# Sample attention in a two-layer hybrid decoder step: probabilities as the stationary operand, value pages streamed on four column groups

**Profiler page.** One profiled execution on the slowest core, in us unless ns is written; L12 is line 12 of the kernel. 1 busy time (PEld: TensorE's weight loads), 2 busy tenths in 40 slices (PEclk: granted clock), 3 DMA queues, 4 the chain that ended last, 5 costly groups with the idle time before them and its releaser, 6 DMA issues.

```text
span 2148.2 us, 29828 instructions
## 1 busy us (share of the span) xinstructions
PE 1991.8 (93%) x11316; PEld 1674.8 (78%) x11318; DVE 708.9 (33%) x1872; ACT 385.1 (18%) x741; POOL 230.2 (11%) x413
## 2 busy tenths in 40 slices
PE   6999988799999999998999989799999999999974
PEld 4787654688888888887777664687999999999973
DVE  5895982310340100012673992341000000000015
ACT  5212343111100000001311443220100100011013
POOL 1223310100000133200222000010000000000110
PEclk8999999699999999999899999779999999999995
DMA  4535431411222233320236211213667777887851
GB/s 168 148 69 167 130 98 50 180 67 59 74 81 81 58 110 116 115 74 30 83 68 184 87 45 49 82 62 121 219 220 244 268 246 251 275 297 265 295 204 49
DMA packets 94494, 294.81 MB, mean 137 GB/s; under 512 B 22295, under 2 KB 23031, under 8 KB 94179
## 3 DMA queue, kind: packets, MB, share of 16 engines
q1 hardware_dynamic: 71218, 223.88, 30.3%
q0 software_dynamic: 23152, 69.17, 11.0%
HBM read 265.45 MB, written 37.77 MB: 141 GB/s over the span
## 4 chain that ended last, share of the span: by engine, by line
PE 76%; DVE 10%; ACT 4%; issue 2%; DMA 1%; POOL 0%; DVEq 0%; POOLq 0%; ACTq 0%; SPq 0%
PE pair L771 36%; PE pair L1167 25%; PE pair L981 2%; PE pair L793 2%; DVE phase L1747 1%; DVE cst L1746 1%; PE pair L1029 1%; PE pair L824 1%; ACT phase L1350 1%; PE pair L949 1%; DVE phase L1805 1%; PE pair L941 1%; PE pair L1042 1%; PE pair L1120 1%; PE pair L1159 1%
## 5 line engine op out<-in xcount | busy, mean ns | idle before, releaser
L771 PE MATMUL pair<-x_res,ring 128*128 128x272 f32 (+2 forms) x2816 | 672.7, 400 | 23.3 <-ACT x_res L1241 12.2
L771 PEld LDWEIGHTS pair<-x_res,ring 128*128 128x128 f32 x2816 | 541.9, 194 | 148.0 <-issue 29.3
L1167 PE MATMUL pair<-phase,ring 128*128 128x136 f32 (+5 forms) x4224 | 539.5, 290 | 9.6 <-issue 8.1
L1167 PEld LDWEIGHTS pair<-phase,ring 128*128 128x128 f32 x4224 | 536.6, 191 | 11.8 <-issue 10.8
L771 PE MATMUL pair<-phase,ring 128*128 128x272 f32 x832 | 194.2, 393 | 2.0 <-DVE mark L2062 2.0
L771 PEld LDWEIGHTS pair<-phase,ring 128*128 128x128 f32 x832 | 157.8, 190 | 35.4 <-DVE mark L2062 2.9
L2094 DVE TENSOR_TENSOR phase<-sg,pair 128x136 f32<-128x136 f32 (+5 forms) x88 | 27.2, 310 | 363.5 <-ACT sg L1448 363.5
L2059 DVE TENSOR_TENSOR phase<-sg,pair 128x544 f32<-128x544 f32 x22 | 15.9, 722 | 264.3 <-PE pair L771 264.3
L1448 ACT ACTIVATE sg<-pair 128x136 f32<-128x136 f32 (+5 forms) x88 | 25.9, 295 | 328.2 <-PE pair L1167 328.2
L981 PE MATMUL pair<-cat,ring 128*128 128x384 f32 (+1 forms) x256 | 72.3, 445 | 4.7 <-DMA ring<-w_out_t 2.5
L2097 DVE COPY phase<-pair 128x272 f32<-128x272 f32 (+5 forms) x32 | 15.0, 468 | 170.5 <-PE pair L1167 170.5
(11 more groups left out here) (380 smaller groups left out, 1853.8 us busy)
## 6 DMA issues: line engine op xcount, KB each, us to landing
ring<-w_gu_t SPq DMA_DIRECT2D x220, 512.0 KB, 4.0
ring<-w_dn_t SPq DMA_DIRECT2D x80, 704.0 KB, 5.3
ring<-w_in_t SPq DMA_DIRECT2D x28, 512.0 KB, 4.5
phase<-page_stage POOLq DMA_DIRECT2D x6, 2048.0 KB, 12.3
ring<-w_out_t SPq DMA_DIRECT2D x48, 256.0 KB, 2.6
ring<-w_ple_t SPq DMA_DIRECT2D x16, 640.0 KB, 6.7
gathered_x<-q POOLq DMA_DIRECT2D x9, 512.0 KB, 9.3
rbias<-f_scratch POOLq DMA_DIRECT2D x2, 2048.0 KB, 9.8
```

What stands on the lines that cost most here:

```text
L771: last = mm(pair[s][0:rows, 512 * half:512 * half + b - a], w(kc), rhs(kc)[:, a:b], start=(i == 0), stop=(i == len(kcs) - 1))
L1167: last = mm(pair[s][:, 512 * j:512 * j + CAPS[e]], w[:, 128 * kc:128 * kc + 128], src[:, kc, :], start=(kc == 0), stop=(kc == kn_ - 1))
```

**Timings so far.**

| | us |
|---|---|
| median of 3 runs | 2141.85 |
| lowest and highest run | 2140.22, 2152.06 |
| the profiled execution's own time | 2149.72 |
| its span, first to last instruction | 2148.2 |
| TensorE busy | 1991.8 (93%) |
| VectorE busy | 708.9 (33%) |
| ScalarE busy | 385.1 (18%) |
| mean granted TensorE clock | 0.942 of 2.4 GHz |

**Reference program.**

```python
def sample_attention(q, k_new, v_new, q_idx, w_idx, kidx_new, cache_k, cache_v, cache_kidx, page_table, rel_bias):
    ...
    idx, valid = select_keys(indexer_scores(q_idx, w_idx, kidx_all), q_pos, topk)
    ...
    v_sel = jnp.where(is_new, gather_rows(v_new, ni).astype(cache_v.dtype), cache_v[phys, off])
    return sparse_attend(q, k_sel.astype(q.dtype), v_sel.astype(q.dtype), q_pos, idx, valid, rel_bias)

def trunk_layer(...):
    ...
    mixed = jnp.concatenate([ssm_out, attn_out.astype(ssm_out.dtype)], axis=-1) @ w_out
    x = layer_norm(ALPHA * x + mixed, ln1_g, ln1_b)
```

**Patch.**

`spv` swaps its operands: the 32 probability columns of a sample are the weights, the 128 columns of the value page are streamed, and the output is [row, value dimension], 32 partitions for each sample, with the samples as the inner loop. A new step `svt` copies it on ScalarE to a new tile `VT` (one for each `m`), a new step `spx` transposes `VT` on TensorE into the second bank of the same pair, and the eight copies to `cat` now follow `spx`. The pair is released by `spx` alone. Two semaphores are new. In the order, `oa` 5 moves from inside `att(3)` to behind the exponentials, `oa` 6 from there to behind the transposes `spt`, and `oa` 7 from there to between `spv` and `spx`; VectorE's additions move likewise.

```diff
--- before.py
+++ after.py
@@ -189,6 +189,7 @@
         cut = Cut(ph, 12608)
         Ls = [cut(SK) for _ in range(2)]
         PTs = [cut(5 * 128).rearrange("p (k c) -> p k c", k=5) for _ in range(2)]
+        VT = [cut(128) for _ in range(2)]
 
         cut = Cut(ph)
         hid = cut(FT * T).rearrange("p (f t) -> p f t", f=FT)
@@ -281,6 +282,7 @@
         ptab_in, staged, staged_sp = sem("ptab_in"), sem("staged"), sem("staged_sp")
         index_in, keys_in, values_in = sem("index_in"), sem("keys_in"), sem("values_in")
         qz_ready, sc_mm, nosel_ready = sem("qz_ready"), sem("sc_mm"), sem("nosel_ready")
+        values_mm, values_out = sem("values_mm"), sem("values_out")
         snmx, sexp, sprob = sem("snmx"), sem("sexp"), sem("sprob")
         pt_in, p_natural, r_mm, gts_ready, gb_mm, gb_ready = sem("p_in"), sem("p_natural"), sem("r_mm"), sem("gts_ready"), sem("gb_mm"), sem("gb_ready")
         ple_used = sem("ple_used")
@@ -363,8 +365,8 @@
             steps += att(0, ("ga", 3)) + [("exp", 1), ("o1", 0), ("norm", 1), ("o1", 1)] + att(1, ("o1", 2))
             steps += lg(2, 0) + [("o1", 3)] + lg(2, 1) + [("exp", 2), ("o1", 4), ("o1", 5), ("norm", 2), ("o1", 6)] + att(2, ("o1", 7))
             steps += lg(3, 0) + [("oa", 0)] + lg(3, 1) + [("exp", 3)] + [("oa", m) for m in (1, 2, 3)] + [("norm", 3)]
-            steps += att(3, ("oa", 4), ("oa", 5)) + [("sl", 0), ("sl", 1), ("sexp", 0), ("sexp", 1), ("oa", 6)]
-            steps += [("spt", 0), ("spt", 1), ("oa", 7), ("spv", 0), ("spv", 1)] + [("ob", m) for m in range(8)]
+            steps += att(3, ("oa", 4)) + [("sl", 0), ("sl", 1), ("sexp", 0), ("sexp", 1), ("oa", 5), ("spt", 0), ("spt", 1), ("oa", 6)]
+            steps += [("spv", 0), ("spv", 1), ("svt", 0), ("svt", 1), ("oa", 7), ("spx", 0), ("spx", 1)] + [("ob", m) for m in range(8)]
             return steps
 
         def front_uses(l):
@@ -372,7 +374,10 @@
             n = [uses_before(l, s) for s in range(4)]
             at, dense, side = {}, 0, 0
             for t in front_plan(l):
-                if t[0] in ("gelu", "exp", "norm", "sexp"):
+                if t[0] in ("gelu", "exp", "norm", "sexp", "svt"):
+                    continue
+                if t[0] == "spx":
+                    at[t] = at[("spv", t[1])]
                     continue
                 if t[0] == "pv" and t[2] or t[0] == "sc" and t[1]:
                     at[t] = at[t[:-1] + (t[-1] - 1,)]
@@ -1023,12 +1028,17 @@
                         s = take(t)
                         after(("spt", m))
                         pe.wait_ge(values_in, 16 * (l + 1))
+                        row = lambda bi: slice(32 * bi, 32 * bi + 32)
+                        for k in range(NPG):
+                            for bi in range(4):
+                                mm(bank(2 * s)[row(bi), 0:128], PTs[m][:, k, row(bi)], pgV[m][:, NPG * bi + k, :], start=(k == 0), stop=False)
                         for bi in range(4):
-                            o = bank(2 * s)[:, 32 * bi:32 * bi + 32]
-                            for k in range(NPG):
-                                mm(o, pgV[m][:, NPG * bi + k, :], PTs[m][:, k, 32 * bi:32 * bi + 32], start=(k == 0), stop=False)
-                            last = mm(o, vtok[0:NS, NQT, :], PTs[m][0:NS, NPG, 32 * bi:32 * bi + 32], start=False, stop=True)
-                        last.then_inc(filled[s], 1)
+                            last = mm(bank(2 * s)[row(bi), 0:128], PTs[m][0:NS, NPG, row(bi)], vtok[0:NS, NQT, :], start=False, stop=True)
+                        last.then_inc(values_mm, 1)
+                    elif kind == "spx":
+                        s = at[t][0]
+                        pe.wait_ge(values_out, 2 * l + m + 1)
+                        nc.tensor.transpose(bank(2 * s + 1)[:, 0:128], VT[m], ident).then_inc(filled[s], 1)
                 for s in range(4):
                     c.n[s] = FRONT_USES[l][s] - 4 + uses_before(l, s)
                 layer_norm(1 + 2 * l)
@@ -1371,9 +1381,12 @@
                         s = full(t)
                         A(PTs[m][:, 0:NPG, :], bank(2 * s).rearrange("p (k c) -> p k c", k=NPG), ACT.Copy)
                         A(PTs[m][0:NS, NPG, :], bank(2 * s + 1)[0:NS, 0:128], ACT.Copy).then_inc(emptied[s], 1)
-                    elif kind == "spv":
+                    elif kind == "svt":
+                        act.wait_ge(values_mm, 2 * l + m + 1)
+                        A(VT[m], bank(2 * at[("spv", m)][0])[:, 0:128], ACT.Copy).then_inc(values_out, 1)
+                    elif kind == "spx":
                         s = full(t)
-                        pv = bank(2 * s)[:, 0:128].rearrange("p (b g i t) -> p g b i t", b=4, g=2, i=4)
+                        pv = bank(2 * s + 1)[:, 0:128].rearrange("p (b g i t) -> p g b i t", b=4, g=2, i=4)
                         for g in range(2):
                             for i in range(4):
                                 o = cat[64 * g:64 * g + 64, 4 + i, SEQ:T].rearrange("p (t b) -> p b t", b=NB)[:, 4 * m:4 * m + 4, :]
@@ -1925,8 +1938,8 @@
                 second_half(1, 0)
                 second_half(2, 0)
                 invert(3)
-                for m in range(3, 6):
-                    second_half(m, 0)
+                second_half(3, 0)
+                second_half(4, 0)
                 for r in range(2):
                     s = full(("sl", r))
                     V.tensor_tensor(Ls[r][:, 0:PAST], bank(2 * s), bs[:, 0:PAST], ALU.add)
@@ -1939,7 +1952,10 @@
                     dve.wait_ge(sexp, 2 * l + r + 1)
                     link(V.reciprocal(nms[r][:, 2:3], nms[r][:, 1:2]))
                     V.tensor_scalar(Ls[r], Ls[r], nms[r][:, 2:3], None, ALU.mult).then_inc(sprob, 1)
-                    second_half(6 + r, 0)
+                    if r == 0:
+                        second_half(5, 0)
+                second_half(6, 0)
+                second_half(7, 0)
                 for m in range(8):
                     second_half(m, 1)
                     s, k = at[("ob", m)]
```

**After the run.** Faster: a run takes 1.6% less time than it did.

The changed kernel took 2105.07 us (median of 4 runs, 2103.02 to 2118.4) beside 2141.03 us before; the ratio is 0.9843 with a 95% interval of 0.9809 to 0.9876, 36 us less. In a second comparison, on another occasion, the same kernel came to 2115.6 against 2147.56 us, ratio 0.9864 (0.9823 to 0.9904), 32 us. The ratios are not those of the medians: the first one stands for 34 us less, 27 to 41 by its interval, the second for 29. The forecast was 28.5 us less, 2113.4; the range of 2105 to 2125 holds the first median by 0.07 us.

A forecast was written before the change was run, and what follows sets the result against it. TensorE's own pace in the old `spv` stage (17.52 and 18.00 us), at half clock, was taken as the bound. 25.9 us of path plus 2.6 us of `ob` make 28.5 us, from 2141.85 to 2113.4; range 2105 to 2125.

The forecast's parts named there:

- the path: Sample attention up to `ob`: 12.7 us less in the first layer, 13.2 in the second, 25.9 us together.
- The product: New `spv` matmuls: 1.27 us a tile, 2.54 a layer, with four column groups side by side.
- Rival 3: In `spv`, no two groups side by side: 4.4 us a tile instead of 1.27, giving 2125.9; 5%.
- The rule on weight loads: Skill's rule, applied to `spv`: a weight load overlaps matmuls in flight only where the row group differs.
- rival 1: In `spv`, each pass waits for its 0.108 us load: 4.3 us over four tiles, giving 2117.7; 8%.
- The tail: From the end of `oa` 7 to `ob`: transposes and eight copies a tile, 2.16 us against 1.1 before.
- The moved tiles: `oa` 5, 6 and 7, each one place later: their 2.58 us neither won nor lost, 0.1 us a layer allowed.
- `ob`: Stage behind the new tail: gains 2.6 us by a fuller clock and earlier weight releases, bounds 0 and 9.2.
- The upper bounds: Most that `ob` could gain: 2.3 us in the second layer, 6.9 us in the first.
- Rival 2: Clock falls already in `spv` or the transposes and comes back only in `ob`, 10.4 us, giving 2123.8; 14%.
- Rival 4: The 160 new `spv` records don't overlap even their latency: slower than before, 0.38 us a record, 2169; 2%.
- Rival 5: Path not shortened, since `ob` weights set the first layer's end; 5 us going would leave 2118; 1%.

The follow-up runs named there:

- samples outside: Changed kernel with the sample and page loops of `spv` exchanged, so each sample's steps follow each other on one column group; 2123.41 us, ratio to before 0.9925.
- product only: New product with its copy and transpose, but the old order (`oa` 7 ahead of `spv`), against the kernel before; 2118.37 us, ratio 0.987.
- dense old product: Kernel before, each value page streaming all 128 probability columns instead of 32, the other 96 computed and not read; 2128.05 us, ratio to before 0.9945.
- later zeros: Changed kernel with POOL's zeros of the first layer held until the last `ob` tile is emptied; 2102.52 us, ratio to before 0.9805.
- product twice: Changed kernel with the matmuls of `spv` done twice, the second time over the first; 2121.07 us, ratio to before 0.9919.

**Why the prediction was right, and what it mis-sized.**

The first median lies 0.07 us inside the range and 8.3 us below the forecast, the second occasion's 2.2 us above it. So the path was forecast well, but that the first comparison fell into the range is luck.

*The product.* Taken as 1.27 us a tile, measured 1.36: 1.01 for four pages, where 0.88 and half of the 0.17 had been reckoned, and 0.35 for the new token, whose eight records in a shape of their own pay the change of shape again. Rival 3, no two groups side by side, is the kernel with the samples outside, 5.28 a tile; the price given for it, 4.4, was low, since without neighbours a matmul pair also costs 0.25 instead of 0.22 and the new token's 0.33.

*The rule on weight loads* (rival 1) would have made the tile 2.4 us by the prediction's prices. Eight passes take 1.01 us, 0.13 each with the change of shape in it, where 128 columns at the pace of the earlier trace rows take 0.11; so the 0.11 us loads lie under the matmuls, all groups using all rows. The Trainium skill ("TensorE: Matmul & The Clock Gate", Part 3) has loads overlap only where the row group differs; for column groups this trace says otherwise.

*The tail.* 2.16 expected, 2.07 measured. *The moved tiles*: 0.1 us a layer allowed, 0.2 measured, since `oa` 7 takes 2.78 us behind the product instead of 2.58. Together the path was to give 25.9 us and gave 12.5 + 13.0 = 25.5.

*`ob`.* This is the term that was mis-sized: 2.6 us, measured 5.3 + 2.4 = 7.7, inside the bounds of 0 and 9.2 (in the second profile 3.9 + 2.4 = 6.3). The step that failed is "the new tail leaves TensorE nearly idle for 2 us just before, after which the clock may fall again". It did not fall in either layer, in either profile. With 6.3 us of near idling it did, and took back 6.1 and 2.7 us. The doubt was not empty: without `oa` 7 ahead of the tail (product only, 2.17 us) the clock fell in one layer of two. The upper bounds were near: 2.3 against 2.4, and 6.9 against 5.3, the rest being the wait for weights that the zeros cause, which moved along with the stage; `ob` takes 10.2 when they are held back.

*Where the gain comes from.* The dense old product isolates the clock: it is 9.7 us of the stages and 4.2 of `ob`. From there the swap without side by side groups (samples outside) brings nothing to the stage (23.0 and 23.6 against 22.9 and 23.5): a sample costs 1.32 us instead of 1.50, and the tail, longer by the transposes and the first tile's copies, takes that back. The interleaving brings 15.6. So the swapped operands as such are worth nothing here: four column groups side by side, and 128 columns streamed for each load where 32 were, with which the clock stayed full, are all of it. The prediction had the first; it told the second as a side effect of the old stage and, in `ob`, gave it too little.

*Rival 2*, a clock that falls in the new stage, did not come: 1.00 to the end of `oa` 7 and on. *Rival 4* did not either. *Rival 5* is seen in its small form: 6.49 us of the first layer's chain still is `w_out_t`, which the later zeros took out for 1.7 us of `ob`. What the first medians show beyond 33.2 us is within the spread of the runs and can't be put down to a place.

**What to carry to other kernels.**

Where small matmuls go to separate column groups, put neighbours in the program on different groups: the same instructions group by group took 3.9 times as long. A stretch of TensorE must be costed with the clock that it leaves to what follows: here the stream of 32 columns for each 128x128 load cost twice, in itself (9.7 us) and in the microseconds behind it (4.2 us), and 96 useless columns paid for themselves. When a transfer starts behind the stage that is shortened, ask what it will lie beside: the zeros' lead over `ob` decided 1.7 us and more of the first layer. Compare stages by their lengths in several profiles when an untouched stretch elsewhere has two values.

**What had not been expected of the hardware.**

The kernel that streams 128 columns instead of 32 through the same 128x128 weights is faster, 1.50 us a group against 2.40, the granted clock 1.00 against 0.50. Two profiles of one and the same kernel differ by 6.2 us in one product of small matmuls (6.72 and 12.94 us), with the clock at 1.00 and 0.52. And a 2.07 us wait of TensorE behind the dense `oa` 7 left the clock full ten times out of ten, in both layers of the changed kernel, its repetition, the kernels with the product twice, with the zeros later and with the samples outside, while one of 6.3 us lowered it in both layers. Directly behind the small matmuls waits of that size or less went with a fall in one layer of two: 2.17 us with the product only, 1.1 with the old product made dense.
